# Gate products of a token-mixer layer: three PSUM readers fewer on VectorE, two copies more on ScalarE, and branch tiles issued in halves

## The chip, the cores and the metric

The program runs on one core of a Trainium2 chip. The metric is the device time of one execution in microseconds (us), lower is better; the time of a kernel is the median of its runs.

## What is computed

One layer of a hybrid decoder for 512 prompt tokens, 16 meta tokens and 8 sample tokens, in float32: a normalisation, one input projection, four token mixers A, B, C and D, the merge of the mixers, an output projection, and a mixture of experts. The change is inside the merge:

```python
gates = jax.nn.sigmoid(xn @ p['w_merge'] + p['b_merge']).reshape(b, l_len, N_BRANCH, D_MODEL)
br = jnp.stack([oa, ob, oc, od], axis=2)
proj = jnp.einsum('blnw,nwd->blnd', br, p['w_branch'])
hres = x + jnp.sum(gates * proj, axis=2) @ p['w_out']
```

`xn` has 1024 channels and 520 merged tokens; each of the four mixers has 1024 gate columns and a 256-channel output that is projected to 1024 columns.

## The kernel before

**Tiling.** Everything is transposed: channels on the 128 partitions, tokens along the row. A gate tile is 128 output columns of one mixer by 520 tokens, in two halves of `HN` = 260. `ORDER` lists the 32 tiles in the order of the mixers C, B, D, A. The first two are computed plainly; the other 30 go in 15 pairs (`PAIRS`, numbered p = 1 to 15 in the text, q = p - 1 in the code). A pair is a 2 x 2 block product (two column tiles, two token halves, two halves of the contraction) made with seven block products in place of eight, the Winograd form of Strassen's method. `product` (L833 to L855) issues product X1 to X7 of a pair, four 128x128 by 128x260 matmuls each. In the profile a matmul with its float32 operands is two records, so a product is 8 records. The weights' sums (`s1`, `s2`, and one half of the ring that is overwritten) are made by GpSimd one pair ahead (`sums`, `last_sum`); the sums of the activations (`t1` to `t4`) are made once.

**Before the change** the order of products is X1, X6, X7, X5, X2, X4, X3 (`PRODUCTS`). Each product starts its own group in one of PSUM banks 0 to 3. ScalarE copies X1 to SBUF; VectorE's `adds` then make seven additions of 128x260, each reading PSUM, in steps "U", "V", "22", "21", "12" (L2018 to L2038), and build the four quarters of the two gate tiles. ScalarE applies four sigmoids (`gates`, L1462) as the quarters are complete. After the seven products come two branch tiles (`branch_tile`, L823), each two halves of two matmuls on the mixer's output `brv`, also through banks 0 to 3; ScalarE copies each out (`projection`, a 128x520 copy, L1319). The merge (gate times projection, added to `acc`) is done by GpSimd up to pair 12 and by VectorE from there on.

**Order by hand.** Every engine's queue is written out. Between the tiles of a pair TensorE has numbered slots (`slot_of`, one after each of the seven products, 8 and 9 after the two branch tiles) with other work: in pairs 3 to 10 two pieces of the samples' attention (`sample_values`, slots 4 and 8, `VALUES`), in pairs 2 to 7 the chunked linear attention of mixer D (`gla`, table `GLA`; `pairs(r)` and `factors`, `arguments`, `keys`, `sample_states`, `chain` are its VectorE parts, and `decays` its ScalarE exponentials in pairs 3, 5 and 6). Mixer D is normalised on VectorE during pair 8 (between the adds "22" and "21"), and mixer A during pair 12; `br_ok` counts the mixers that are ready, and the first branch tile of pairs 4, 8 and 12 waits for it. The statistics products `DOS` (pair 8) and `AOS` (pair 12) feed these normalisations through a ScalarE square root and a VectorE reciprocal. `pj` counts tiles finished by TensorE, `pj_free` tiles evicted, `g_a` ScalarE's and `g_v` VectorE's steps in the pairs, `mg_used` merges done.

After pair 15 the output projection follows (`out_tile`, L1061), whose first tile uses banks 0 and 1.

## Time and profile before

| | us |
|---|---|
| median of 3 runs | 842.24 |
| lowest, highest | 838.71, 845.58 |
| span of the profiled execution | 838.6 |
| TensorE busy in the span | 793.9 |
| VectorE, ScalarE, GpSimd busy | 382.8, 225.8, 277.5 |
| pairs 1 to 15, from the first product to the first output tile | 291.9 to 593.4 |

The profile is of one execution. Its span is what the table compares with the median: no time around the span is shown beside it, and the median is 3.6 us above it, within the spread of the three runs. Start times are counted from the start of the span. A row of the timeline merges adjacent instructions of one kind; the brackets give the idle time of the engine before them and who ended it.

### The profile page before, as it was taken

Reading aid. Unit: us, or ns where it says so; the run is one execution under the profiler, and the core shown is the slowest. Engines: PE = TensorE matmul, PEld = TensorE weight load, DVE = VectorE, ACT = ScalarE, POOL = GpSimd, SP = SyncE. Lnnn points to the kernel's source line nnn. Section 1 sums busy time; section 2 is a strip of 40 time slices with the busy share of each in tenths; the row PEclk is TensorE's granted clock in tenths of the full one; section 3 lists DMA queues with packets and bytes.
Section 4 is the critical chain, followed back from the end, with each engine's and each line's share of the span. In section 5 each row is a group of like instructions: output and inputs, shape, how many; then the busy total and the mean of one; then the engine's idle time right before and its main releaser. Section 6 shows DMA issues by size and latency. Waiting matters only on the chain.

```text
span 838.6 us, 14311 instructions
## 1 busy us (share of the span) xinstructions
PE 793.9 (95%) x5314; PEld 566.9 (68%) x5314; DVE 382.8 (46%) x700; ACT 225.8 (27%) x427; POOL 277.5 (33%) x204
## 2 busy tenths in 40 slices
PE   8999999989999999899999999999999789999991
PEld 7887777666677787677776777888888544333330
DVE  4671676757478588654550411543311632031210
ACT  4222324331423635114224212421201521020110
POOL 0000421244554773236453554523000021242223
PEclk9999999999999999999999999999999989999997
DMA  9243632245555531245443461161156769999943
GB/s 367 90 147 90 214 101 77 76 143 157 163 182 186 165 120 63 77 139 164 147 156 113 156 199 64 64 214 65 51 196 257 286 237 361 391 373 376 384 164 48
DMA packets 72154, 147.23 MB, mean 176 GB/s; under 512 B 13207, under 2 KB 47016, under 8 KB 70036
## 3 DMA queue, kind: packets, MB, share of 16 engines
q1 hardware_dynamic: 65716, 135.43, 46.4%
q0 software_dynamic: 5920, 10.82, 5.1%
q8 instruction: 42, 0.69, 0.3%
q14 instruction: 28, 0.23, 0.1%
q10 hardware_dynamic: 448, 0.06, 0.1%
HBM read 137.71 MB, written 18.90 MB: 187 GB/s over the span
## 4 chain that ended last, share of the span: by engine, by line
PE 76%; DVE 10%; DMA 4%; POOL 3%; SPq 3%; issue 2%; ACT 2%; POOLq 0%; DVEq 0%; ACTq 0%
PE ps L854 21%; PE ps L578 12%; PE ps L1157 7%; PE ps L1061 7%; PE ps L823 6%; PE ps L1226 4%; PE ps L621 3%; PE ps L593 3%; DMA br<-in_w 3%; PE ps L876 2%; PE ps L923 2%; PE ps L653 2%; SPq L484 2%; POOL kv L2420 1%; PE ps L567 1%
## 5 line engine op out<-in xcount | busy, mean ns | idle before, releaser
L578 PE MATMUL ps<-xn,ring 128*128 128x268 f32 (+1 forms) x576 | 140.0, 399 | 1.0 <-ACT qb L1319 0.9
L578 PEld LDWEIGHTS ps<-xn,ring 128*128 128x128 f32 x576 | 109.3, 194 | 26.7 <-issue 3.4
L2420 POOL TENSOR_TENSOR kv<-kv,sgd 128x1024 f32<-128x1024 f32 (+1 forms) x32 | 80.8, 2536 | 121.4 <-DVE tmp L1765 70.2
L1462 ACT ACTIVATE sgt<-sgt,vec 128x260 f32<-128x260 f32 x60 | 30.2, 511 | 142.7 <-DVE sgt L2027 82.9
L2510 POOL DMA_INDIRECT out_y<-cst,gtab x24 | 37.3, 1555 | 79.7 <-DVE cst L2345 38.9
L823 PE MATMUL ps<-br,ring 128*128 128x260 f32 x256 | 61.6, 387 | 0.8 <-DVE sgt L2038 0.8
L854 PE MATMUL ps<-xn,ring 128*128 128x260 f32 x240 | 58.7, 387 | 1.0 <-ACT tmp L1319 1.0
L854 PE MATMUL ps<-xn,qb 128*128 128x260 f32 x240 | 59.1, 390 | 0.0
L1061 PE MATMUL ps<-qk,ring 128*128 128x260 f32 x256 | 56.5, 383 | 0.0
L823 PEld LDWEIGHTS ps<-br,ring 128*128 128x128 f32 x256 | 47.6, 190 | 11.3 <-issue 2.8
L1061 PEld LDWEIGHTS ps<-qk,ring 128*128 128x128 f32 x256 | 48.6, 190 | 7.8 <-issue 0.4
L854 PEld LDWEIGHTS ps<-xn,ring 128*128 128x128 f32 x240 | 44.5, 190 | 11.4 <-issue 4.8
L854 PEld LDWEIGHTS ps<-xn,qb 128*128 128x128 f32 x240 | 46.2, 194 | 7.6 <-issue 0.2
L1798 DVE TENSOR_REDUCE sgd<-kv 128x32 f32<-128x1024 f32 (+1 forms) x32 | 40.4, 1279 | 8.1 <-POOL kv L2420 8.0
L2332 DVE TENSOR_TENSOR ring<-ring,ps 128x256 f32<-128x256 f32 x12 | 5.1, 422 | 71.1 <-ACT ring L1618 71.1
L2464 POOL TENSOR_TENSOR qb<-qb,ring 128x512 f32<-128x512 f32 x15 | 19.5, 1297 | 51.6 <-PE ps L854 51.6
L2459 POOL TENSOR_TENSOR qb<-ring 128x512 f32<-128x512 f32 x15 | 22.6, 1507 | 34.5 <-PE ps L854 34.3
L2018 DVE TENSOR_TENSOR sgt<-ps,sgt 128x260 f32<-128x260 f32 x15 | 6.4, 428 | 59.1 <-PE ps L854 59.1
L621 PE MATMUL ps<-ring,xn 128*128 128x128 f32 x256 | 31.4, 285 | 0.0
L621 PEld LDWEIGHTS ps<-ring,xn 128*128 128x128 f32 x256 | 30.9, 201 | 0.6 <-ACT tmp L1319 0.3
L1972 DVE COPY_PREDICATED vtok<-cst,ps 128x1024 f32<-128x1024 int32 x16 | 20.9, 1305 | 22.4 <-PE ps L923 22.4
L593 PE MATMUL ps<-kv,ring 128*128 128x268 f32 x128 | 29.9, 392 | 1.2 <-DMA ring<-in_w_in 0.8
(474 smaller groups left out, 1448.9 us busy)
## 6 DMA issues: line engine op xcount, KB each, us to landing
ring<-in_w_mg SPq DMA_DIRECT2D x32, 640.0 KB, 4.4
kv<-in_kc SPq DMA_DIRECT2D x128, 128.0 KB, 2.1
kv<-in_vc SPq DMA_DIRECT2D x128, 128.0 KB, 2.1
ring<-in_w_in SPq DMA_DIRECT2D x24, 512.0 KB, 4.6
kv<-in_w SPq DMA_DIRECT2D x8, 1024.0 KB, 14.7
br<-in_w SPq DMA_DIRECT2D x7, 1024.0 KB, 18.6
sgd<-in_w SPq DMA_DIRECT2D x6, 1024.0 KB, 18.5
qk<-in_w SPq DMA_DIRECT2D x6, 1024.0 KB, 14.5
```

The source lines that it names most:

```text
L578: mm = pe.matmul(ps[:, 2 * (t % 2) + h, 0:hw], wsl(c, k), xnv[:, k, col0 + h * hw:col0 + (h + 1) * hw], start=(k == 0), stop=(k == KT - 1))
L593: mm = pe.matmul(ps[:, EARLY[name] + h, 0:HT], wsl(c, k), xgv[:, k, h * HT:(h + 1) * HT], start=(k == 0), stop=(k == KT - 1))
L621: pe.matmul(ps[:, 2 * (t % 2), b * P:(b + 1) * P], xnv[:, k, b * P:(b + 1) * P], wsl(c, k), start=(k == 0), stop=(k == KT - 1))
L823: mm = pe.matmul(ps[:, bk + h, 0:HN], wsl(CAT[f"G{n}{m}"], KT + k), brv[:, BR[n] + k, h * HN:(h + 1) * HN], start=(k == 0), stop=(k == 1))
L854: mm = pe.matmul(ps[:, bk, 0:HN], w[:, k * P:(k + 1) * P], x, start=(k == 0), stop=(k == 3))
L1061: mm = pe.matmul(ps[:, 2 * (m % 2) + h, 0:HN], ring[:, s0:s0 + P], acc[:, k, h * HN:(h + 1) * HN], start=(k == 0), stop=(k == KT - 1))
L1157: mm = pe.matmul(ps[rows, i % ROUNDS, :], xeT[i % (2 * ROUNDS)][:, k, rows], slot[(i // ROUNDS * 12 + k - k % 2 + g // 2) % STREAM][2 * (g ...
L1226: mm = pe.matmul(ps[rows, LAST_OUT[r][n] if last else 6 + n, :], hT[r][:, f, rows], w[g][2 * f + n], start=(f == 0), stop=(f == 1), tile_p ...
L1462: act.activation(g, g, ACT.Sigmoid, bias=vv(V_BM + 8 * "ABCD".index(n) + m + i)).then_inc(g_a, 1)
L1798: dve.tensor_reduce(row, kb.rearrange("p s (m d) -> p s m d", d=32), X, ALU.add).then_inc(k_used, 1)
L2420: pool.tensor_tensor(kb, kb, qbc[:, b:b + 1, :].to_broadcast([P, HALF // 2 + (half and u), 256]), ALU.mult)\
L2510: pool.indirect_dma_start(out=o["y"], out_offset=on_rows(to), in_=rows.rearrange("p a n -> p (a n)"), in_offset=None, bounds_check=N - 1, ...
```

## The change

Three things are changed, all inside the pairs.

1. The order of products is X1, X7, X6, X2, X5, X3, X4. X1, X6, X5 and X3 accumulate in one bank ("chain"), X7 and X4 in another ("both"), X2 stands in a third ("single"); the pairs swap the two halves of banks 0 to 3 in turn. ScalarE copies the chain bank after X1, after X6 and after X5 (`partial`), and applies the sigmoid of the last quarter from the bank itself after X3. VectorE has three additions per pair, "11", "22" and "21". So a pair has 3 additions on VectorE where there were 7, and 7 operations of 260 columns on ScalarE where there were 5.
2. The branch tiles are issued in halves: the first half of the first tile stands after the fifth product (X5 and its slot), before X3 and X4; slot 8 stands between the halves of the second tile. The waits move with them: `br_ok` and the addition "11" are waited for at the first half.
3. In the table `GLA` one step of pair 3 goes to pair 4 and one of pair 5 to pair 6. `out_tile(0)` waits for the eviction of the last branch tile `PA7` rather than of `PA6`.

The other steps of VectorE's queue keep their places; where an addition is gone, its neighbours close up (in pairs 3 to 6 with small shifts: in pair 3 `pairs(0)` and `factors(0)` now stand ahead of the first addition).

```diff
-PRODUCTS = [1, 6, 7, 5, 2, 4, 3]
+PRODUCTS = [1, 7, 6, 2, 5, 3, 4]
...
+PAIR_BANKS = [((0, 1), (2, 3)), ((2, 3), (0, 1))]
...
-BANK |= {f"P{n}{m}": 2 * (m % 2) for n, m in ORDER[2:]} | {"DOS": 6, "AOS0": 6, "AOS1": 4}
+BANK |= {f"P{n}{m + h}": PAIR_BANKS[q % 2][1 - h][0] for q, (n, m) in enumerate(PAIRS) for h in range(2)} | {"DOS": 6, "AOS0": 6, "AOS1": 4}
...
-GLA = {2: {9: "v"}, 3: {2: 0, 5: 1, 6: 2, 7: 3, 8: 4, 9: 5}, 4: {1: 6, 2: 7}, 5: {5: 8, 6: 9, 7: 10, 8: 11, 9: 12}, 6: {1: 13},
+GLA = {2: {9: "v"}, 3: {2: 0, 5: 1, 6: 2, 7: 3, 9: 4}, 4: {1: 5, 2: 6, 3: 7}, 5: {5: 8, 6: 9, 7: 10, 9: 11}, 6: {1: 12, 2: 13},
...
+            def branch_half(n, m, h):
+                for k in range(2):
+                    mm = pe.matmul(ps[:, BANK[f"P{n}{m}"] + h, 0:HN], wsl(CAT[f"G{n}{m}"], KT + k),
+                                   brv[:, BR[n] + k, h * HN:(h + 1) * HN], start=(k == 0), stop=(k == 1))
+                return mm
...
+                (chain, both), (single, _) = PAIR_BANKS[q % 2]
+                free_chain, free_single = (EV[f"P{PAIRS[q - 1][0]}{PAIRS[q - 1][1] + h}"] if q else LAST[h] for h in range(2))
                 if j == 1:
                     loaded(a)
+                    pe.wait_ge(pj_free, free_chain + 1)
+                if j == 7:
                     loaded(b)
-                    pe.wait_ge(pj_free, done01 + 1)
+                    pe.wait_ge(g_s, 4 * q + 2)
+                    pe.wait_ge(g_t, 1)
                 if j == 6:
-                    pe.wait_ge(pj_free, done23 + 1)
                     pe.wait_ge(g_s, 4 * q + 3)
-                    pe.wait_ge(g_t, 3)
+                    pe.wait_ge(g_t, 2)
+                    pe.wait_ge(g_a, 7 * q + 1)
+                if j == 2:
+                    pe.wait_ge(pj_free, free_single + 1)
                 if j == 5:
                     pe.wait_ge(g_t, 4)
-                if j == 2:
-                    pe.wait_ge(g_a, 5 * q + 1)
-                if j == 4:
-                    pe.wait_ge(g_v, 7 * q + 1)
+                    pe.wait_ge(g_a, 7 * q + 2)
                 if j == 3:
                     pe.wait_ge(g_s, 4 * q + 4)
-                    pe.wait_ge(g_v, 7 * q + 4)
-                bk = {1: 0, 6: 2, 7: 1, 5: 3, 2: 0, 4: 2, 3: 3}[j]
+                    pe.wait_ge(g_a, 7 * q + 4)
+                if j == 4:
+                    pe.wait_ge(g_t, 3)
+                    pe.wait_ge(g_v, 3 * q + 2)
+                bk = {1: chain, 6: chain, 5: chain, 3: chain, 7: both, 4: both, 2: single}[j]
...
-                    mm = pe.matmul(ps[:, bk, 0:HN], w[:, k * P:(k + 1) * P], x, start=(k == 0), stop=(k == 3))
+                    mm = pe.matmul(ps[:, bk, 0:HN], w[:, k * P:(k + 1) * P], x, start=(k == 0 and j in (1, 7, 2)), stop=(k == 3),
+                                   skip_group_check=(j in (6, 5, 3, 4)))
...
                         slot_of(p, at + 1)
-                if m == 0:
-                    pe.wait_ge(br_ok, p // 4 + 1)
-                pe.wait_ge(g_v, 7 * q + 5)
-                branch_tile(n, m)
+                    if at == 4:
+                        if m == 0:
+                            pe.wait_ge(br_ok, p // 4 + 1)
+                        pe.wait_ge(g_v, 3 * q + 1)
+                        branch_half(n, m, 0)
+                branch_half(n, m, 1).then_inc(pj, 1)
+                pe.wait_ge(g_a, 7 * q + 6)
+                branch_half(n, m + 1, 0)
                 slot_of(p, 8)
-                pe.wait_ge(g_v, 7 * q + 7)
-                branch_tile(n, m + 1)
+                pe.wait_ge(g_v, 3 * q + 3)
+                branch_half(n, m + 1, 1).then_inc(pj, 1)
                 slot_of(p, 9)
...
                 if m < 2:
-                    pe.wait_ge(pj_free, EV[f"PA{6 + m}"] + 1)
+                    pe.wait_ge(pj_free, EV["PA7"] + 1)
...
+                done = ps[:, PAIR_BANKS[q % 2][0][0], 0:HN] if (i, j) == (0, 1) else g
+                act.activation(g, done, ACT.Sigmoid, bias=vv(V_BM + 8 * "ABCD".index(n) + m + i)).then_inc(g_a, 1)
+
+            def partial(q, j, i, h):
+
+                n, m = PAIRS[q]
+                act.wait_ge(pj, AT[f"X{j}{n}{m}"] + 1)
+                act.wait_ge(mg_used, 2 * q + 1 + i)
+                act.activation(sgtv[:, i, h * HN:(h + 1) * HN], ps[:, PAIR_BANKS[q % 2][0][0], 0:HN], ACT.Copy).then_inc(g_a, 1)
...
-                act.wait_ge(g_v, 7 * q + 3)
+                partial(q, 6, 1, 0)
+                act.wait_ge(g_v, 3 * q + 1)
+                gates(q, 0, 0)
+                partial(q, 5, 1, 1)
+                act.wait_ge(g_v, 3 * q + 2)
                 gates(q, 1, 1)
-                act.wait_ge(g_v, 7 * q + 5)
-                gates(q, 0, 0)
                 if p == 6:
                     decays(DECAYS[p])
+                act.wait_ge(pj, AT[f"X3{n}{m}"] + 1)
+                gates(q, 0, 1)
                 if p == 7:
                     gla_samples()
-                act.wait_ge(g_v, 7 * q + 6)
+                act.wait_ge(g_v, 3 * q + 3)
                 gates(q, 1, 0)
-                act.wait_ge(g_v, 7 * q + 7)
-                gates(q, 0, 1)
...
-                c11, c12, c21, c22 = [sgtv[:, i, j * HN:(j + 1) * HN] for i in range(2) for j in range(2)]
-                if k == "U":
-                    dve.wait_ge(pj, AT[f"X6{n}{m}"] + 1)
-                    dve.wait_ge(g_a, 5 * q + 1)
-                    tt(c12, ps[:, 2, 0:HN], c11, ALU.add).then_inc(g_v, 1)
-                if k == "V":
+                c11, _, c21, c22 = [sgtv[:, i, j * HN:(j + 1) * HN] for i in range(2) for j in range(2)]
+                (_, both), (single, _) = PAIR_BANKS[q % 2]
+                if k == "11":
+                    dve.wait_ge(pj, AT[f"X2{n}{m}"] + 1)
+                    dve.wait_ge(g_a, 7 * q + 1)
+                    tt(c11, ps[:, single, 0:HN], c11, ALU.add).then_inc(g_v, 1)
+                if k == "22":
                     dve.wait_ge(pj, AT[f"X7{n}{m}"] + 1)
-                    dve.wait_ge(mg_used, 2 * q + 2)
-                    dve.wait_ge(g_v, 7 * q + 1)
-                    tt(c21, ps[:, 1, 0:HN], c12, ALU.add).then_inc(g_v, 1)
-                if k == "22":
-                    dve.wait_ge(pj, AT[f"X5{n}{m}"] + 1)
-                    dve.wait_ge(g_v, 7 * q + 2)
-                    tt(c22, ps[:, 3, 0:HN], c21, ALU.add).then_inc(g_v, 1)
-                    tt(c12, ps[:, 3, 0:HN], c12, ALU.add).then_inc(g_v, 1)
+                    dve.wait_ge(g_a, 7 * q + 4)
+                    tt(c22, ps[:, both, 0:HN], c22, ALU.add).then_inc(g_v, 1)
                 if k == "21":
-                    dve.wait_ge(pj, AT[f"X2{n}{m}"] + 1)
-                    tt(c11, ps[:, 0, 0:HN], c11, ALU.add).then_inc(g_v, 1)
                     dve.wait_ge(pj, AT[f"X4{n}{m}"] + 1)
-                    dve.wait_ge(g_v, 7 * q + 3)
-                    tt(c21, ps[:, 2, 0:HN], c21, ALU.add).then_inc(g_v, 1)
-                if k == "12":
-                    dve.wait_ge(pj, AT[f"X3{n}{m}"] + 1)
-                    dve.wait_ge(g_v, 7 * q + 4)
-                    tt(c12, ps[:, 3, 0:HN], c12, ALU.add).then_inc(g_v, 1)
+                    dve.wait_ge(g_a, 7 * q + 2)
+                    tt(c21, ps[:, both, 0:HN], c21, ALU.add).then_inc(g_v, 1)
...
-            adds(7, "U")
-            adds(7, "V")
+            adds(7, "11")
             dve.wait_ge(pj_free, EV["DOS"] + 1)
             link(dve.reciprocal(dsd, dsd))
             adds(7, "22")
...
                 ins = tt(brv[:, 6 + g, :], brv[:, 6 + g, :], drv[:, g, META:T], ALU.mult)
             ins.then_inc(br_ok, 1)
             adds(7, "21")
-            adds(7, "12")
...
             a_scale(0)
-            adds(11, "U")
-            adds(11, "V")
+            adds(11, "11")
             a_scale(1)
             adds(11, "22")
             a_norm(0)
             a_norm(1)
             adds(11, "21")
-            adds(11, "12")
```

## Rows read from the trace of the kernel before

**Rows 1.** The page's part 1: busy time, share of the span, instructions

```profile
PE 793.9 (95%) x5314; PEld 566.9 (68%) x5314; DVE 382.8 (46%) x700; ACT 225.8 (27%) x427; POOL 277.5 (33%) x204
```

**Rows 2.** Windows over the pairs: length, busy time of each engine, granted clock, DMA

```profile
291.90:594.70 302.80, 298.31 (x1967) 236.82 (x1968) 143.25 (x205) 89.09 (x150) 133.85 (x114) 0.99 0.38 123
350.00:594.70 244.70, 244.70 (x1684) 192.99 (x1681) 96.46 (x148) 69.03 (x122) 106.69 (x84) 1.00 0.41 131
```

**Rows 3.** Waits of TensorE: instruction, releaser, us in total, times, longest

```profile
PE ps L1121 <- DVE ring L2289: 4.2, 1, 4.2
PE ps L923 <- DVE vtok L1972: 2.3, 1, 2.3
```

**Rows 4.** Windows around two of TensorE's waits, columns as in rows 2

```profile
323.40:326.00 2.60, 2.56 (x15) 2.28 (x16) 2.53 (x4) 1.55 (x3) 1.29 (x1) 1.00 0.75 250
344.60:346.00 1.40, 1.36 (x17) 1.14 (x17) 0.63 (x2) 0.92 (x2) 0.00 (x0) 0.79 0.70 190
346.00:349.30 3.30, 3.30 (x10) 2.40 (x8) 1.29 (x1) 0.00 (x0) 0.00 (x0) 0.57 0.00 0
```

**Rows 5.** Timeline of pair 14: start, length, engine, operation, idle before

```profile
561.81 1.92 PE L854 MATMUL ps<-xn,ring 128*128 128x260 f32 x8
563.76 0.39 ACT L1522 ACTIVATE sgt<-ps 128x260 f32<-128x260 f32 x1 [1.09 <-PE ps L854]
565.52 0.43 DVE L2018 TENSOR_TENSOR sgt<-ps,sgt 128x260 f32<-128x260 f32 x1 [1.33 <-PE ps L854]
574.75 0.51 ACT L1462 ACTIVATE sgt<-sgt,vec 128x260 f32<-128x260 f32 x1 [1.24 <-DVE sgt L2038]
576.12 0.60 ACT L1319 ACTIVATE cst<-ps 128x520 f32<-128x520 f32 x1 [0.86 <-PE ps L823]
577.59 1.92 PE L854 MATMUL ps<-xn,ring 128*128 128x260 f32 x8
```

**Rows 6.** Timeline of pair 8: statistics of mixer D and its normalisation

```profile
453.71 1.92 PE L854 MATMUL ps<-xn,ring 128*128 128x260 f32 x8
461.27 3.39 DVE L2133 RECIPROCAL tmp<-tmp 128x520 f32<-128x520 f32 x1
465.37 0.75 DVE L2136 SCALAR_TENSOR_TENSOR br<-br,vec,tmp 128x520 f32<-128x520 f32 x1
467.56 0.70 DVE L2137 TENSOR_TENSOR br<-br,dr 128x520 f32<-128x520 f32 x1
468.91 1.92 PE L823 MATMUL ps<-br,ring 128*128 128x260 f32 x8
```

**Rows 7.** Timeline of pair 12: statistics of mixer A and its normalisation

```profile
530.24 1.92 PE L854 MATMUL ps<-xn,ring 128*128 128x260 f32 x8
536.05 3.39 DVE L2152 RECIPROCAL kv<-kv 128x520 f32<-128x520 f32 x1
540.15 1.42 DVE L2146 SCALAR_TENSOR_TENSOR br<-br,small,kv 128x520 f32<-128x520 f32 x2
```

**Rows 8.** Timeline of the end of pair 9: the last tile, two ScalarE copies

```profile
490.69 2.02 PE L823 MATMUL ps<-br,ring 128*128 128x260 f32 x8
490.80 0.38 ACT L1547 ACTIVATE sgd<-ps 128x256 f32<-128x256 f32 x1 [2.16 <-PE ps L876]
491.08 0.60 ACT L1319 ACTIVATE cst<-ps 128x520 f32<-128x520 f32 x1
```

**Rows 9.** Timeline of pairs 2, 3, 5, 6 and 7: the long operations

```profile
314.67 1.11 ACT L1525 ACTIVATE sgd<-sgd 128x1088 f32<-128x1088 f32 x1 [2.57 <-DVE sgd L1940]
337.67 4.43 DVE L1962 TENSOR_TENSOR tmp<-tmp,dqk 128x3072 f32<-128x3072 f32 x1
385.69 3.36 DVE L1962 TENSOR_TENSOR tmp<-tmp,dqk 128x3072 f32<-128x3072 f32 x1 [0.70 <-ACT tmp L1473]
418.19 1.91 ACT L1473 ACTIVATE tmp<-tmp 128x2048 f32<-128x2048 f32 x1
435.08 2.04 DVE L1991 TENSOR_TENSOR dv<-qb,g 128x512 f32<-128x512 f32 x1
```

More of the change, by code:

```diff
@@ L814, in gate_tile @@
                 tiled(f"G{n}{m}", HN, META, between)
-            def branch_tile(n, m):
-                name = f"P{n}{m}"
-                bk = BANK[name]
-                if AT[name] < FIRST:
-                    free(AT[name])
-                for h in range(2):
-                    for k in range(2):
-                        mm = pe.matmul(ps[:, bk + h, 0:HN], wsl(CAT[f"G{n}{m}"], KT + k),
-                                       brv[:, BR[n] + k, h * HN:(h + 1) * HN], start=(k == 0), stop=(k == 1))
-                mm.then_inc(pj, 1)
+            def branch_half(n, m, h):
[3 more added lines that the diff above has]
+                return mm
+            def branch_tile(n, m):
+                free(AT[f"P{n}{m}"])
+                branch_half(n, m, 0)
+                branch_half(n, m, 1).then_inc(pj, 1)
             def product(j, q):
@@ L830, in product @@
                 a, b = CAT[f"G{n}{m}"], CAT[f"G{n}{m + 1}"]
-                done01, done23 = (EV[f"P{PAIRS[q - 1][0]}{PAIRS[q - 1][1] + h}"] if q else LAST[h] for h in range(2))
+                (chain, both), (single, _) = PAIR_BANKS[q % 2]
+                free_chain, free_single = (EV[f"P{PAIRS[q - 1][0]}{PAIRS[q - 1][1] + h}"] if q else LAST[h] for h in range(2))
                 if j == 1:
                     loaded(a)
+                    pe.wait_ge(pj_free, free_chain + 1)
+                if j == 7:
                     loaded(b)
-                    pe.wait_ge(pj_free, done01 + 1)
+                    pe.wait_ge(g_s, 4 * q + 2)
+                    pe.wait_ge(g_t, 1)
                 if j == 6:
-                    pe.wait_ge(pj_free, done23 + 1)
                     pe.wait_ge(g_s, 4 * q + 3)
-                    pe.wait_ge(g_t, 3)
+                    pe.wait_ge(g_t, 2)
+                    pe.wait_ge(g_a, 7 * q + 1)
+                if j == 2:
+                    pe.wait_ge(pj_free, free_single + 1)
                 if j == 5:
                     pe.wait_ge(g_t, 4)
-                if j == 2:
-                    pe.wait_ge(g_a, 5 * q + 1)
-                if j == 4:
-                    pe.wait_ge(g_v, 7 * q + 1)
+                    pe.wait_ge(g_a, 7 * q + 2)
                 if j == 3:
                     pe.wait_ge(g_s, 4 * q + 4)
-                    pe.wait_ge(g_v, 7 * q + 4)
-                bk = {1: 0, 6: 2, 7: 1, 5: 3, 2: 0, 4: 2, 3: 3}[j]
+                    pe.wait_ge(g_a, 7 * q + 4)
[3 more added lines that the diff above has]
+                bk = {1: chain, 6: chain, 5: chain, 3: chain, 7: both, 4: both, 2: single}[j]
                 w = {1: half_of(a, 0), 2: half_of(a, 1), 7: half_of(b, 0), 4: half_of(b, 1), 5: s1, 6: s2, 3: s2}[j]
@@ L1548, in _ @@
                 if p == 7:
-                    act.wait_ge(g_a, 5 * q + 5)
+                    act.wait_ge(g_a, 7 * q + 7)
                     act.wait_ge(mg_used, 2 * p - 1)
@@ L2042, in b_scale @@
                 link(dve.reciprocal(bsd[:, t, :], bsd[:, t, :]))
-            adds(0, "U")
             b_scale(0)
-            adds(0, "V")
+            adds(0, "11")
             adds(0, "22")
@@ L2062, in _ @@
             arguments(0, 0)
+            arguments(0, 1)
             adds(1, "21")
-            arguments(0, 1)
-            adds(1, "12")
             arguments(0, 2)
@@ L2070, in _ @@
             sample_weights()
-            adds(2, "U")
             pairs(0)
             factors(0)
-            adds(2, "V")
+            adds(2, "11")
             adds(2, "22")
@@ L2077, in _ @@
             dve.wait_ge(msk_ok, 1)
+            pairs(2)
             adds(2, "21")
-            pairs(2)
-            adds(2, "12")
             pairs(3)
@@ L2085, in _ @@
             pairs(6)
-            adds(3, "U")
             pairs(7)
-            adds(3, "V")
+            adds(3, "11")
             arguments(1, 0)
@@ L2091, in _ @@
             arguments(1, 1)
+            arguments(1, 2)
             adds(3, "21")
-            arguments(1, 2)
-            adds(3, "12")
-            adds(4, "U")
-            adds(4, "V")
+            adds(4, "11")
             factors(1)
@@ L2100, in _ @@
             pairs(8)
+            pairs(9)
             adds(4, "21")
-            pairs(9)
-            adds(4, "12")
             pairs(10)
@@ L2108, in _ @@
             pairs(13)
-            adds(5, "U")
-            adds(5, "V")
+            adds(5, "11")
             arguments(2, 0)
@@ L2139, in _ @@
             adds(7, "21")
-            adds(7, "12")
             for q in range(8, 11):
-                for k in ("U", "V", "22", "21", "12"):
+                for k in ("11", "22", "21"):
                     adds(q, k)
@@ L2173, in _ @@
                 merge(2 * q - 23)
-                for k in ("U", "V", "22", "21", "12"):
+                for k in ("11", "22", "21"):
                     adds(q, k)
```

18 lines of the change are left out of this document (6 added, 12 removed).

## Prediction

> **What bounds the kernel now.** I read the page's busy times first: TensorE is busy 95% of the span [rows 1]. Then the windows over the pairs, where the change lies: from 291.9 to 594.7 TensorE is busy 298.31 of 302.80 us, and from 350 on it is never idle, while VectorE works less than half of the time [rows 2]. So TensorE's queue sets the end of this stretch, and the change leaves it the same matmuls. Taking four additions per pair from VectorE frees an engine that nobody waits for after 350. All that it can win is what TensorE loses today: 302.80 - 298.31 = 4.5 us idle, and a slow clock after the one long wait here. That wait is for a step of mixer D's attention on VectorE, 2.3 us [rows 3]. Behind it the granted clock reads 0.79 and then 0.57 of the full 2.4 GHz, so part of it at the lower level, 1.2 GHz [rows 4]. Lost there are 1.40 x 0.21 + 3.30 x 0.43 = 1.7 us. The ceiling of a gain is 4.5 + 1.7 = 6.2 us. What the change can cost is a new wait on TensorE, so I go through the new waits in the order of its queue.
>
> **The plain pair.** Pair 14 runs from 561.81 to 577.59, nine tiles in 15.78 us, 1.753 us for a product and 0.88 for half a branch tile [rows 5]. The same rows give the reactions: ScalarE starts its copy at 563.76, 0.20 us after the first product's end at 561.81 + 1.75, and takes 0.39 us; VectorE's addition takes 0.43, a sigmoid 0.51, the copy of a branch tile 0.60. From the pair's start:
> - X6 waits for the copy of X1, X5 for the copy of X6. Each has a whole product (1.75 us) between and needs 0.20 + 0.39. Hidden by X7 and by X2.
> - X3 waits for the copy of X5, with only the half tile (0.88 us) between. TensorE wants its weights about 0.2 us before the matmul, so the limit is 0.67; the copy needs 0.59, and about 0.05 to be seen. Hidden by a hair; I take 0 and keep 0.2 us per pair, 3 us for 15, as the upper end.
> - X4 waits for the addition "22", the second tile for the sigmoid of X3 and for "21"; each has at least 1.75 us for under 1 us of work.
> - The next X1 waits for the copy of the first branch tile. X4 ends at 13.15; "21" and a sigmoid end at 14.3, the copy at 14.9, before 15.6. Hidden.
>
> So in plain pairs the change costs and wins nothing: four additions (4 x 0.43 us) go from an idle VectorE, and two ScalarE operations of 0.39 come in beside matmuls.
>
> Here the Trainium skill speaks against the change. Trainium Architecture — The Big Picture, "The five engines, in one table", says that simple arithmetic doesn't belong on ScalarE, VectorE being up to about three times faster per element. By that the copy would take up to an estimated 1.2 us, X3 would wait some 0.7 us in every pair, and the sum would be about 11 us higher. The trace's own copy of this shape takes 0.39 us against 0.43 for the addition, so the row decides.
>
> **Pairs 4 and 6 to 10.** Slot 8 now stands ahead of the last half tile rather than of a whole tile. In pair 9 the work after slot 8 starts at 490.69, ScalarE empties the slot's result at 490.80 and copies the first branch tile from 491.08 to 491.68, that is 0.99 us after slot 8 [rows 8]. The next X1 needs that copy. Before, a whole tile hid it; now half a tile does, with its weights due after about 0.7 us. Cost 0.3 us in six pairs (3 and 5 have a step in slot 9 as cover): 1.8 us. Bounds 0 and 0.5 each.
>
> **Mixer D, pair 8.** The first half tile needs the normalised mixer and now stands ahead of X3 and X4. VectorE makes it in this order: "11" (after X2), the reciprocal, "22", four operations. From the pair's start at 453.71 [rows 6]: X1, X7, the statistics, X6 and X2 are five tiles, 8.77 us; + 0.2 + 0.35 for "11" = 9.3; + 3.39 for the reciprocal = 12.7; + 0.4 for "22" = 13.1; the four operations took 465.37 to 468.26, 2.9 us: ready at 16.0. TensorE is there after six tiles and slot 4. Before, its eight tiles and slot 4 ended at 468.91, at 15.2, so slot 4 is 15.2 - 8 x 1.753 = 1.2 us, and it arrives at 6 x 1.753 + 1.2 = 11.7. Wait: 4.3 us. Before, there was none, as "11" did not stand ahead of the reciprocal and two more products came first. Bounds: "22" needs X5's copy, so at least 0.8 + 0.4 + 2.9 - 0.2 = 3.9; at most 5.
>
> **Mixer A, pair 12.** The same with "11", the second reciprocal, "22", two operations [rows 7]: X2 ends at 7.0; 7.6; + 3.39 = 11.0; + 0.4; + 1.42 = 12.8. TensorE is there at 5 x 1.753 = 8.8. Wait: 4.0 us. Bounds 2.4 (behind X5 alone) and 4.5.
>
> **The clock after them.** No row shows these waits. After a wait of 2.3 us the clock fell, costing 1.7 us [rows 3, 4]. After the shorter one that ended at 323.4 it stayed at 1.00 [rows 4]. Both new waits are longer than 2.3, and TensorE's longest now, 4.2 us, is of their size [rows 3]. I take 1.7 us behind each, 3.4 in all; bounds 0 and 2 each.
>
> **Long operations that now stand ahead of something TensorE needs** [rows 9], with the offsets of the neighbouring tiles:
> - Pair 2: the copy of X6 stands behind the exponential (ended 315.78), which waits for VectorE; X5 needs it. About 0.9 net.
> - Pair 3: `factors(0)`, 4.43 us, now ahead of "11", which the first half tile awaits: about 2.3 us with a slow clock, in the place of today's wait of 2.3 us. Net -0.5.
> - Pair 5: `factors(1)`, 3.36 us, now starts behind "11" and slot 5 needs it: 1.1.
> - Pair 6: the exponential of 1.91 and the table loads around it now stand ahead of the sigmoid of X3, for which the second branch tile waits: 1.8.
> - Pair 7: "11" now stands ahead of `keys` and `sample_states` (whose last operation is 2.04), and slot 5 needs them: 1.5.
>
> Together 4.8 us, estimates; each is bounded by nothing and by its row's length, 0 to 10 in all. The steps of mixer D moved to the next pair cost what they did: they are the same records, and their VectorE partners are ready. SyncE's loads follow the same tiles; the last half tile's delay of 0.9 us after slot 8 is short against a pair.
>
> **The tail.** `out_tile(0)` now waits for the copy of the very last tile, 0.26 + 0.60 + 0.2 [rows 5] = 1.1 us. Bounds 0 and 1.2.
>
> **Sum.** 1.8 + 4.3 + 4.0 + 3.4 + 4.8 + 1.1 = 19.4 us. On the profiled span: 838.6 + 19.4 = 858.0. The median of the runs is 3.6 above that span: 842.2 + 19.4 = 861.6. Nothing behind the pairs takes it back: the expert weights are loaded once the merges are done.
>
> **Rivals.**
> 1. *Only the two long waits.* The clock holds and the long operations, slot 8 and the tail hide: 8.3 us, up to 15 with part of them: 850 to 857. For it: each small term is a fraction of a tile. Against it: the clock fell behind a shorter wait. 0.18.
> 2. *More slow clock.* Behind the waits of pairs 2, 6 and 7 (0.9 to 1.8 us, between the one that left the clock up and the one that did not) it falls too, 3 x 1.7 = 5 us, and X3 waits up to 3 us: 866 to 870. 0.15. The Trainium skill has such a case (TensorE: Matmul & The Clock Gate, "A second HAM failure mode: psum-queue depth-cycling"): frequent short idles between groups of matmuls that cycle through PSUM make the clock swing. The trace agrees so far only for the wait of 2.3 us.
> 3. *Not slower.* The lighter VectorE queue removes the waits of pairs 1 to 3, up to 6.2 us: 836 to 842. It takes that `br_ok` comes before X5 ends in pairs 8 and 12, four us sooner than the rows add up to. 0.05.
>
> The forecast, 857 to 866, keeps 0.62. About 1% (8.4 us) is what a measurement of this kernel can tell from no change: slower by more is over 850.7. Chances: faster 0.03, same 0.05, slower 0.92. The range for 8 in 10 is 852 to 870.
>
> **What would show it.** In the profile after: TensorE waiting some 4 us at the branch tile in pairs 8 and 12 for VectorE's normalisation; a granted clock near half behind them; pairs 13 to 15 still 15.8 us long; X1 of pair 9 waiting some 0.3 us for ScalarE; VectorE's busy time down by about 60 x 0.4 = 24 us. Wrong would be: plain pairs longer than 15.8 (the copy of X5 is not hidden), or no wait in pair 12.

## The result, and the profile after

| | before | after |
|---|---|---|
| median of the runs beside each other (4 each) | 841.73 us (838.71 to 845.58) | 861.53 us (859.65 to 865.93) |
| ratio after / before, with its 95% interval | | 1.0232 [1.0192, 1.0272] |
| span of the profiled execution | 838.6 us | 864.1 us |
| first product of the pairs to first output tile | 291.93 to 593.38, 301.45 us | 294.42 to 618.62, 324.20 us |

The changed kernel is 2.3% slower. Its profiled execution took 865.93 us and is the slowest of its four, 4.4 above their median, so the rows below show a little more loss than the median has: 2.5 us of it lie ahead of the pairs, where nothing was changed (294.42 against 291.93), and some 2.4 in pair 3 (shown further on). Over the pairs the loss is 324.20 - 301.45 = 22.75 us.

The page's part 1 of the kernel after, with the columns of [rows 1]:

```profile
PE 808.7 (94%) x5314; PEld 572.8 (66%) x5314; DVE 361.3 (42%) x640; ACT 236.8 (27%) x457; POOL 277.4 (32%) x204
```

The same 5314 matmuls. VectorE has 60 operations and 21.5 us less, ScalarE 30 operations and 11 us more: the edit did what it says. TensorE is busy for 15 us longer with the same work, 305.84 - 297.01 = 8.8 of them over the pairs (297.01 is the kernel before's busy time from 291.9 to 593.4), so a part of the loss is a slower clock and not waiting. Windows over the pairs and behind the two largest new waits, with the columns of [rows 2]:

```profile
294.40:618.60 324.20, 305.84 (x1960) 237.84 (x1960) 121.08 (x144) 99.77 (x179) 134.29 (x114) 0.97 0.37 115
479.10:481.00 1.90, 1.87 (x4) 1.50 (x5) 0.00 (x0) 0.00 (x0) 0.00 (x0) 0.50 0.12 39
481.00:484.40 3.40, 3.40 (x9) 2.66 (x8) 0.00 (x0) 0.00 (x0) 0.00 (x0) 0.51 0.00 0
560.27:562.16 1.89, 1.89 (x4) 1.51 (x5) 0.00 (x0) 0.00 (x0) 0.00 (x0) 0.50 0.04 9
562.16:566.80 4.64, 4.64 (x13) 3.71 (x12) 0.00 (x0) 0.48 (x1) 0.88 (x1) 0.56 0.00 0
```

TensorE's idle time over the pairs went from 4.5 us to 324.20 - 305.84 = 18.4, and behind both waits the granted clock reads 0.50 to 0.56, the lower level of 1.2 GHz nearly throughout. The largest of TensorE's waits in the pairs that are new or longer in the kernel after, and the one that the prediction named in pair 7, columns as in [rows 3]:

```profile
PE ps L819 <- DVE br L2131: 5.1, 1, 5.1
PE ps L819 <- DVE br L2139: 4.0, 1, 4.0
PE ps L819 <- ACT sgt L1475: 2.0, 1, 2.0
PE ps L819 <- DVE sgt L2039: 1.9, 1, 1.9
PE ps L931 <- DVE tmp L1998: 1.7, 1, 1.7
PE ps L931 <- DVE tmp L1982: 1.0, 1, 1.0
PE ps L958 <- DVE dv L2011: 0.3, 1, 0.3
```

In this order they stand in pairs 8, 12, 6, 3, 3, 5 and 7. Smaller ones stand at the first output tile (0.8) and twice in pair 2 (0.6 each). The first two are the first half tile of the branch (L819) waiting for the last operation of mixer D's and mixer A's normalisation. The 2.3 us of [rows 3] in pair 3 is gone; a new wait of 1.9 stands there, and the wait of 1.7 was one of 1.2 in the kernel before.

The timeline of pair 8 of the kernel after (start, length, engine, operation, idle before), from its start at 462.08:

```profile
471.12 0.43 DVE L2039 TENSOR_TENSOR sgt<-ps,sgt 128x260 f32<-128x260 f32 x1 [18.35 <-PE ps L861]
471.46 3.39 DVE L2127 RECIPROCAL tmp<-tmp 128x520 f32<-128x520 f32 x1
471.99 2.02 PE L861 MATMUL ps<-xn,qb 128*128 128x260 f32 x8
474.89 0.43 DVE L2043 TENSOR_TENSOR sgt<-ps,sgt 128x260 f32<-128x260 f32 x1
475.24 0.75 DVE L2130 SCALAR_TENSOR_TENSOR br<-br,vec,tmp 128x520 f32<-128x520 f32 x1
476.02 1.65 DVE L2131 TENSOR_TENSOR br<-br,dr 128x520 f32<-128x520 f32 x1
...
478.37 0.70 DVE L2131 TENSOR_TENSOR br<-br,dr 128x520 f32<-128x520 f32 x1
479.13 2.10 PE L819 MATMUL ps<-br,ring 128*128 128x260 f32 x4 [5.12 <-DVE br L2131]
481.02 3.58 PE L861 MATMUL ps<-xn,qb 128*128 128x260 f32 x8
```

This is the chain of the prediction: VectorE had stood idle for 18 us until "11", and only behind it starts the reciprocal, then "22", then four operations, and TensorE is idle for 5.12 us. The half tile then takes 2.10 us instead of 1.04, and X3 3.58 instead of 1.92: that is the clock. Pair 12 of the kernel after is the same with two operations:

```profile
554.99 3.39 DVE L2145 RECIPROCAL kv<-kv 128x520 f32<-128x520 f32 x1
558.76 1.45 DVE L2139 SCALAR_TENSOR_TENSOR br<-br,small,kv 128x520 f32<-128x520 f32 x2
560.27 2.10 PE L819 MATMUL ps<-br,ring 128*128 128x260 f32 x4 [3.96 <-DVE br L2139]
```

A plain pair is as long as before: pair 14 begins at 586.13 and pair 15 at 601.91, so 15.78 us, as in [rows 5].

**Pair by pair.** Each pair's length is the distance between the starts of its first product and the next pair's, read so in both timelines. One step of the attention (1.29 us of matmuls) moved from pair 3 to 4 and one from 5 to 6; the losses below leave that out.

| pair | before | after | loss | predicted |
|---|---|---|---|---|
| 2 | 17.83 | 18.75 | 0.92 | 0.9 |
| 3 | 31.70 | 31.00 | 0.59 | -0.5 |
| 4 | 21.23 | 22.66 | 0.14 | 0.3 |
| 5 | 24.73 | 24.69 | 1.25 | 1.1 |
| 6 | 19.94 | 23.65 | 2.42 | 1.8 + 0.3 |
| 7 | 29.93 | 30.49 | 0.56 | 1.5 + 0.3 |
| 8 | 20.29 | 28.48 | 8.19 | 4.3 + 1.7 + 0.3 |
| 9, 10, 11 | 56.24 | 56.81 | 0.57 | 0.6 |
| 12 | 15.78 | 22.98 | 7.20 | 4.0 + 1.7 |
| 13, 14 | 31.57 | 31.56 | 0 | 0 |
| 15 and the way to the output | 15.79 | 16.71 | 0.92 | 1.1 |
| sum | | | 22.75 | 19.4 |

### The profile page after: what moved, and what is told of

The parts are those of the page before. It is cut to its first block, busy times and chain, and to the rows that moved or that the text cites. A ratio compares the mean times of both kernels' runs of the same rounds, so it can differ in the third digit from the quotient of the medians.

```text
span 864.1 us, 14322 instructions
## 1 busy us (share of the span) xinstructions
PE 808.7 (94%) x5314; PEld 572.8 (66%) x5314; DVE 361.3 (42%) x640; ACT 236.8 (27%) x457; POOL 277.4 (32%) x204
## 4 chain that ended last, share of the span: by engine, by line
PE 78%; DVE 12%; POOL 3%; ACT 2%; issue 2%; DMA 2%; POOLq 0%; SPq 0%; DVEq 0%; ACTq 0%
PE ps L861 20%; PE ps L579 11%; PE ps L1169 10%; PE ps L1073 7%; PE ps L819 6%; PE ps L1238 5%; PE ps L622 3%; PE ps L594 3%; PE ps L931 2%; PE ps L884 2%; PE ps L654 2%; POOL kv L2411 1%; PE ps L1158 1%; PE ps L568 1%; DMA tmp<-in_xT 1%
## 5 line engine op out<-in xcount | busy, mean ns | idle before, releaser
L819 PE MATMUL ps<-br,ring 128*128 128x260 f32 x256 | 66.7, 398 | 13.6 <-DVE br L2131 5.1
L819 PEld LDWEIGHTS ps<-br,ring 128*128 128x128 f32 x256 | 48.1, 194 | 26.3 <-DVE br L2131 5.5
L861 PE MATMUL ps<-xn,qb 128*128 128x260 f32 x240 | 63.2, 410 | 0.0
L2039 DVE TENSOR_TENSOR sgt<-ps,sgt 128x260 f32<-128x260 f32 x15 | 6.4, 428 | 88.1 <-PE ps L861 88.1
L1475 ACT ACTIVATE sgt<-sgt,vec 128x260 f32<-128x260 f32 x45 | 23.0, 511 | 69.5 <-DVE sgt L2047 31.8
L1482 ACT ACTIVATE sgt<-ps 128x260 f32<-128x260 f32 x45 | 17.4, 386 | 83.4 <-PE ps L861 71.5
L2462 POOL TENSOR_TENSOR qb<-ring,qb 128x512 f32<-128x512 f32 x15 | 19.5, 1302 | 58.9 <-PE ps L861 58.9
L2422 POOL TENSOR_TENSOR cst<-sgt,cst 128x520 f32<-128x520 f32 x16 | 20.6, 1285 | 46.2 <-ACTq L1487 46.2
L2450 POOL TENSOR_TENSOR qb<-ring 128x512 f32<-128x512 f32 x15 | 21.9, 1459 | 41.1 <-PE ps L861 40.9
```

The costliest lines, as they stand in the source:

```text
L819: mm = pe.matmul(ps[:, BANK[f"P{n}{m}"] + h, 0:HN], wsl(CAT[f"G{n}{m}"], KT + k), brv[:, BR[n] + k, h * HN:(h + 1) * HN], start=(k == 0), ...
L861: mm = pe.matmul(ps[:, bk, 0:HN], w[:, k * P:(k + 1) * P], x, start=(k == 0 and j in (1, 7, 2)), stop=(k == 3), skip_group_check=(j in (6, ...
L1475: act.activation(g, done, ACT.Sigmoid, bias=vv(V_BM + 8 * "ABCD".index(n) + m + i)).then_inc(g_a, 1)
```

## The experiments

My theory: the loss is the early half tile, which in pairs 8 and 12 needs the normalised mixer before VectorE has it, and the slow clock behind those two waits; everything else is small. Rivals: the order on VectorE is the cause and not the place of the half tile; the clock after a wait is not decided by that wait; and the ScalarE copies cost something in every pair.

**e1_late_half_8_12.** In pairs 8 and 12 alone the first half tile goes back behind the products.

```diff
-                    if at == 4:
+                    if at == (7 if p in (8, 12) else 4):
```

> The changed kernel, with the first half tile of pairs 8 and 12 alone moved back behind X4. Theory (the loss is mainly the two waits for a mixer's normalisation and the slow clock behind them): pair 8 falls from 28.5 to about 21.3 us and pair 12 from 23.0 to about 16.6 (0.8 each stays, as X3 then waits for the copy of X5), about 14 us in all, ratio to the kernel before about 1.007. Rival (the loss is spread, from ScalarE's copies in the accumulation of every pair): most of the loss stays, ratio above 1.015.

Measured: 849.98 us, ratio 1.0121 [1.0088, 1.0154], between the 1.007 of the theory and the 1.015 of the rival. Pair 8 is 23.41 long (28.48), pair 12 17.55 (22.98), the pairs beside them as in the kernel after. So the place of the half tile in two of fifteen pairs is worth 5.1 + 5.4 = 10.5 us. Pair 8 stayed 2 us longer than I expected, since the half tile still waited there, 1.8 us, for the same operation. This wait of the edited kernel I had put at nothing:

```profile
PE ps L819 <- DVE br L2131: 1.8, 1, 1.8
```

**e2_norm_first.** The half tile stays early; VectorE normalises before it adds "11" and "22".

```diff
-            adds(7, "11")
             ...
-            adds(7, "22")
             ...
+            adds(7, "11")
+            adds(7, "22")
```

Pair 12 likewise: `a_scale(0)`, `a_scale(1)`, `a_norm(0)`, `a_norm(1)`, and then the two additions.

> The changed kernel, with VectorE's order alone changed: in pairs 8 and 12 the reciprocals and the normalisation stand ahead of the additions 11 and 22. Theory (the queue order on VectorE makes most of the wait): the waits at the half tile fall from 5.1 and 4.0 to about 2.1 and 2.0 us, pair 8 to about 22.6 us and pair 12 to about 17.9, ratio 1.010, or 1.014 if the clock still falls behind waits of 2 us. Rival (the wait is TensorE arriving too early, whatever VectorE's order): waits stay above 3.5 us, ratio above 1.018.

Measured: 851.24 us, 1.0145 [1.0103, 1.0187]; pair 8 is 21.91 long, pair 12 18.97. The timeline of its pair 8, columns as above:

```profile
462.72 3.40 DVE L2126 RECIPROCAL tmp<-tmp 128x520 f32<-128x520 f32 x1 [15.57 <-ACT tmp L1331]
468.36 0.70 DVE L2129 TENSOR_TENSOR br<-br,dr 128x520 f32<-128x520 f32 x1
468.98 0.42 DVE L2039 TENSOR_TENSOR sgt<-ps,sgt 128x260 f32<-128x260 f32 x1
469.54 1.11 PE L819 MATMUL ps<-br,ring 128*128 128x260 f32 x4 [1.15 <-DVE sgt L2039]
```

The normalised mixer is ready at 469.06, and the half tile now waits 1.15 us, and for "11" instead (L2039), because it is written to the bank that the addition "11" reads. The half tile takes 1.11 us, so the clock stayed up. In pair 12 the same wait is 2.95 us long, where I had expected 2.0, and the clock stayed up behind that one too (window behind it, columns as in [rows 2]):

```profile
547.00:551.00 4.00, 3.93 (x18) 3.44 (x19) 0.43 (x1) 1.74 (x4) 1.69 (x2) 1.00 0.01 4
```

So the ratio is that of my case with a falling clock (1.014), but not for its reason. The order on VectorE alone is worth 28.48 - 21.91 = 6.6 us in pair 8 and 4.0 in pair 12. It is the other part of the cause: the half tile is early and "11" is ahead of the reciprocal. This gain and that of e1_late_half_8_12 overlap, and can't be added.

**e3_keep_busy.** While the half tile waits in pairs 8 and 12, TensorE runs extra matmuls into a free bank (9 and 7 of them; their results are used by nothing).

```diff
+                        if p in (8, 12):
+                            pe.wait_ge(pj_free, EV["DOS" if p == 8 else "AOS1"] + 1)
+                            for _ in range(9 if p == 8 else 7):
+                                pe.matmul(ps[:, 7 if p == 8 else 5, 0:HN], ident, cst[:, 0:HN], start=True, stop=True)
```

> The changed kernel, with extra matmuls of 128x128 by 128x260 into an idle PSUM bank, results unused: 9 in pair 8 and 7 in pair 12, ahead of the wait for the mixer. They fill about 4.0 and 3.1 us of waits of 5.1 and 4.0 us and move nothing else. Theory (about 6 us of the loss is the clock that falls behind the two waits): the granted clock stays at 1.00 there, pair 8 takes about 25.7 us and pair 12 about 19.8, ratio about 1.016. Rival (the rows behind the waits are long for another reason, or the clock falls all the same): both pairs keep their length, ratio 1.023.

Measured: 853.8 us, 1.0165 [1.0132, 1.0198]; pair 8 is 25.92 long, pair 12 20.06. The half tile and X3 of pair 8 in its timeline, and a window of it around them:

```profile
472.06 1.14 PE L819 MATMUL ps<-br,ring 128*128 128x260 f32 x4 [1.18 <-DVE br L2135]
473.04 1.92 PE L861 MATMUL ps<-xn,qb 128*128 128x260 f32 x8
...
467.00:476.00 9.00, 7.82 (x36) 6.48 (x35) 4.91 (x6) 1.35 (x3) 3.91 (x3) 1.00 0.28 89
```

The half tile starts no sooner, since VectorE is as late as before; what is gone is the clock alone: half tile and X3 take 1.14 and 1.92 instead of 2.10 and 3.58, at a granted clock of 1.00. It is worth 28.48 - 25.92 = 2.6 us in pair 8 and 22.98 - 20.06 = 2.9 in pair 12. The windows after the waits say the same: 1.90 x 0.50 + 3.40 x 0.49 = 2.6, and 1.89 x 0.50 + 4.64 x 0.44 = 3.0.

**e4_no_spacer.** The half tile goes behind the products in all pairs, so that nothing stands between X5 and X3, which waits for the copy of X5.

```diff
-                    if at == 4:
+                    if at == 7:
```

> The changed kernel, with the first half tile moved behind X4 in all pairs, so nothing stands between X5 and X3. Theory (ScalarE's copy of X5 takes 0.2 + 0.39 + 0.05 us from the product's end, which the half tile hides by a hair): every plain pair is 0.8 us longer, 16.6 us for 15.8, pairs 8 and 12 lose their long waits, ratio about 1.019. Rival (the copy is not on the path): plain pairs stay at 15.8 us, ratio about 1.005.

Measured: 860.52 us, 1.0234 [1.0176, 1.0291]. What it wins in pairs 8 and 12 it loses in the others: plain pairs are 16.59 long (15.78), as expected; the time is above the 1.019 expected, which its interval takes in. From its timeline of pair 14, and its list of waits:

```profile
586.87 0.39 ACT L1482 ACTIVATE sgt<-ps 128x260 f32<-128x260 f32 x1 [0.78 <-PE ps L861]
587.40 1.99 PE L861 MATMUL ps<-xn,qb 128*128 128x260 f32 x8 [0.57 <-ACT sgt L1482]
...
PE ps L861 <- ACT sgt L1482: 9.6, 13, 2.8
```

The copy that I took as hidden by a hair costs 0.81 us per pair once its cover is gone. So it was the half tile that hid it.

**e5_tail_and_pair6.** Two small edits of the kernel after: the first output tile takes the banks that come free first, and in pair 6 ScalarE runs the exponential of 1.91 us behind the sigmoids.

```diff
-                    pe.wait_ge(pj_free, EV["PA7"] + 1)
+                    pe.wait_ge(pj_free, EV[f"PA{6 + m}"] + 1)
...
-                if p == 6:
-                    decays(DECAYS[p])
                 act.wait_ge(pj, AT[f"X3{n}{m}"] + 1)
                 gates(q, 0, 1)
+                if p == 6:
+                    decays(DECAYS[p])
```

> The changed kernel with two edits. (a) The output projection starts in banks 2 and 3, so out_tile(0) waits for PA6 as before the change. Theory (the tail's loss is the wait for the copy of the last tile): pair 15 falls from 16.7 to 15.8 us. (b) In pair 6 the exponential decays(2) goes behind the sigmoid of X3 rather than ahead of it. Theory (the 2.0 us wait in pair 6 is for that sigmoid): that wait vanishes, and one of about 1.1 us appears at the next X1, as the branch tile's copy then comes late; pair 6 takes about 22.5 us for 23.65. Rival for both: the lengths stay. Together some 2 us less than the changed kernel, too little for the ratio to tell.

Measured: 861.76 us in two runs, 1.0234 [1.0170, 1.0298]. Both places gave at least what was expected: pair 15 is 15.78 long (16.71), pair 6 21.98 (23.65, and 22.5 expected). They make 2.6 us together. Pair 3 was 2.4 shorter too, though the clock fell in it (its clock is taken up further on), and the first output tile began at 610.67 instead of 618.62, so 7.95 us earlier; yet the span is only 2.7 shorter. The other 5.2 were lost behind the pairs, where in the experts' stage TensorE waited 4.5 us for a weight load (L1238), 1.2 in the kernel before.

Whether the earlier start of the output tiles brought this or the execution did, I did not try. Two runs can't resolve 2.6 us here, so the gain of the two edits is shown in the pairs and not in the time.

**c1_wait_short and c2_wait_long.** The clock by itself: the kernel before, where in pairs 13, 14 and 15 the branch tiles also wait for an extra reciprocal on VectorE, which makes TensorE wait 1.92 or 2.92 us.

```diff
+                if p >= 13:
+                    pe.wait_ge(msk_ok, p - 11)
                 branch_tile(n, m)
...
+                dve.reciprocal(ea[:, 0:200], xnv[:, 0, META:META + 200]).then_inc(msk_ok, 1)
```

(360 columns in c2_wait_long.)

> The kernel before, with an extra reciprocal of 200 columns on VectorE at the end of pairs 13, 14 and 15, and a wait for it on TensorE ahead of their first branch tile: a wait of about 1.9 us with nothing else changed. Theory (whether the clock falls behind a wait of about 2 us is not settled by its length: pair 3 of the changed kernel fell behind 1.9 us, pair 6 did not behind 2.0): of the three pairs some fall and some do not; a pair without a fall is about 17.8 us for 15.8. Rival (the clock never falls behind a wait of 1.9 us by itself): all three read 1.00.

> The same with 360 columns, a wait of about 2.9 us in each of pairs 13, 14 and 15. Theory (waits of 3 us and more bring the clock down to half for about 4 us of matmuls each, which costs 1.7 to 3 us): each pair is 15.8 + 2.9 and 1.7 to 3 more, 20.5 to 21.7 us. Rival (the clock falls only behind longer waits): 18.8 us each, clock 1.00.

Measured, one run each: 850.52 and 853.87 us. Pairs 13 to 15 are 19.63, 17.94 and 19.63 long with the short wait, and 18.94, 20.63 and 20.63 with the long one. The branch tiles behind the wait in the timelines, first pairs 13 and 14 of c1_wait_short:

```profile
561.27 5.43 PE L823 MATMUL ps<-br,ring 128*128 128x260 f32 x16 [1.92 <-DVE ea L2178]
580.90 3.75 PE L823 MATMUL ps<-br,ring 128*128 128x260 f32 x16 [1.92 <-DVE ea L2178]
```

then the same pairs of c2_wait_long:

```profile
562.29 3.75 PE L823 MATMUL ps<-br,ring 128*128 128x260 f32 x16 [2.92 <-DVE ea L2178]
581.23 5.43 PE L823 MATMUL ps<-br,ring 128*128 128x260 f32 x16 [2.92 <-DVE ea L2178]
```

Equal work behind equal waits takes 3.75 or 5.43 us. The fall costs 1.69 us where it happens (19.63 - 17.94, 20.63 - 18.94), the same behind both waits, and it happened behind two of three waits in both kernels. The wait's length alone doesn't decide it here, and the third us of waiting cost no more clock.

**b1_pairs_first.** The kernel before with one line moved in pair 3: VectorE makes mixer D's decay differences before the two additions, so that the step behind the 2.3 us wait of [rows 3] is ready sooner.

```diff
             factors(0)
+            pairs(1)
             adds(2, "V")
             adds(2, "22")
-            pairs(1)
```

> The kernel before, with VectorE's pairs(1) ahead of the additions V and 22 in pair 3. Theory (the 2.3 us wait of the kernel before and the slow clock behind it are the order of VectorE's queue): the wait falls to about 1.1 us and the clock stays, pair 3 takes about 28.9 us for 31.7, ratio 0.997. Rival (the clock falls behind this wait too, or the additions now come late for TensorE): pair 3 above 30 us, ratio 1.000.

Measured: 838.97 us in 10 runs against 840.29 of the kernel before in 13, ratio 0.9972 [0.9944, 0.9999]. Pair 3 is 29.16 long (31.70), the wait of 2.3 us is gone from the list of waits, and the other pairs are as before. It is 0.3% faster than the kernel before, and its interval only just leaves 1 out. The theory missed the clock, though: it fell in this pair 3 all the same, behind an earlier wait of 1.20 us, behind which it had stayed at 1.00 in the kernel before. The end of that wait, and a window behind it:

```profile
332.25 1.16 PE L923 MATMUL ps<-dqk 32*128 32x128 f32 x16 [1.20 <-DVE tmp L1978]
...
333.80:338.00 4.20, 4.20 (x13) 3.32 (x13) 3.90 (x7) 1.48 (x3) 0.00 (x0) 0.59 0.00 0
```

So the moved line took away the wait and not the slow clock.

**h1_early_half_alone.** The kernel before, with nothing but the first half of the branch tile moved behind the fifth product in pairs 8 and 12.

```diff
+                    if p in (8, 12) and at == 4:
+                        pe.wait_ge(br_ok, p // 4 + 1)
+                        pe.wait_ge(g_v, 7 * q + 5)
+                        half_tile(n, m, 0)
```

> The kernel before with one part of the change alone: in pairs 8 and 12 the first half of the first branch tile is issued after the fifth product; banks, additions and all else as before. Theory (the early half tile by itself makes a wait, and the addition 11 ahead of the reciprocal makes it longer): in pair 8 the normalisation ends about 14.6 us after the pair's start and one addition follows, TensorE arrives at 11.7: a wait of about 3.2 us, in pair 12 about 3.0; with a clock fall behind each, pair 8 takes 25 to 26 us for 20.3 and pair 12 20.5 to 22 for 15.8. Rival (all of the wait comes from VectorE's new order): waits under 1 us, both pairs within 1 us of before.

Measured: 849.77 us, 1.0089 [1.0056, 1.0123]; pair 8 is 25.40 long, 5.1 more than before, pair 12 20.59, 4.8 more. The end of VectorE's work, the half tile in its pair 8, and the window behind the wait:

```profile
468.08 0.70 DVE L2150 TENSOR_TENSOR br<-br,dr 128x520 f32<-128x520 f32 x1
468.70 0.42 DVE L2044 TENSOR_TENSOR sgt<-ps,sgt 128x260 f32<-128x260 f32 x1
469.27 1.47 PE L829 MATMUL ps<-br,ring 128*128 128x260 f32 x4 [3.19 <-DVE sgt L2044]
...
469.20:473.60 4.40, 4.33 (x12) 3.51 (x13) 0.00 (x0) 0.47 (x1) 0.00 (x0) 0.61 0.44 119
```

The half tile alone, without any accumulation and with VectorE's old list, makes a wait of 3.19 us. It is an addition that ends it, 0.3 us behind the normalisation, so it is not quite the same wait as in the kernel after, but all of it stands behind the same reciprocal. The clock behind it adds 4.40 x 0.39 = 1.7 us. The early half tile alone then makes 9.9 us of the 15.4 lost in the two pairs. The other 5.5 came with the rest of the change: the waits are longer by 5.12 - 3.19 = 1.9 and (pair 12, where it is 2.89 here) 3.96 - 2.89 = 1.1 us, with "11" ahead of the reciprocal, and the slow clock behind them costs 2.6 and 2.9 us in place of 1.7 each.

**e6_best_of_change.** The change with all that the runs above taught: the late half tile in pairs 8 and 12, "11" behind the reciprocal and "22" behind the normalisation, and both edits of e5_tail_and_pair6.

> The changed kernel with what the runs point to: first half tile of pairs 8 and 12 behind X4; VectorE makes the reciprocals first, then 11, the normalisation, 22; the output projection starts in banks 2 and 3; decays(2) of pair 6 behind the sigmoid of X3. Theory: pair 8 about 21.3 us, pair 12 about 16.6, pair 6 22.0, pair 15 15.8, about 16 us less than the changed kernel with a slow clock in pair 3 and 18 without, ratio to the kernel before about 1.003 to 1.006, so still not faster. Rival (freeing VectorE wins something once the waits are gone): ratio below 0.997.

Measured: 846.98 us in 10 runs, 1.0066 [1.0037, 1.0096]: the loss is down from 2.3% to 0.7%, and it is still slower than the kernel before. Pair 8 is 21.46 long; pair 12, which I expected at 16.6, is 18.36. The timeline of its pair 12:

```profile
536.95 3.40 DVE L2145 RECIPROCAL kv<-kv 128x520 f32<-128x520 f32 x1
540.39 0.43 DVE L2039 TENSOR_TENSOR sgt<-ps,sgt 128x260 f32<-128x260 f32 x1
540.45 1.28 POOL L2450 TENSOR_TENSOR qb<-ring 128x512 f32<-128x512 f32 x1 [2.24 <-PE ps L861]
540.85 0.51 ACT L1475 ACTIVATE sgt<-sgt,vec 128x260 f32<-128x260 f32 x1 [2.27 <-DVE sgt L2039]
541.27 0.37 ACT L1482 ACTIVATE sgt<-ps 128x260 f32<-128x260 f32 x1
541.78 1.99 PE L861 MATMUL ps<-xn,qb 128*128 128x260 f32 x8 [1.42 <-POOL qb L2450]
```

The last row names GpSimd's L2450 as the releaser, but that operation makes a sum for the next pair. In e4_no_spacer the same product waited for the copy of X5 (L1482), and here that copy ends at 541.64, 0.14 ahead of the product, because it stands in ScalarE's queue behind the sigmoid of "11", and that behind the addition "11", which began at 540.39 although X2 had ended at 538.45. The wait for the reciprocal had only moved from TensorE's half tile to ScalarE's copy. X4 then waits another 0.68 us for the addition "22", which stands behind the normalisation.

## Why the prediction came out

The forecast was 861.6 us, and the median is 861.53. That is closer than its terms were, and luck has a part in it. In the profiled execution the misses, on both sides, do not cancel: the pairs and the way to the output lose 22.75 us against 19.4 of the sum. That execution is the slowest of its four, 4.4 us above their median. With pair 3 as long as in five kernels made from the changed one (28.6 us for 31.0) its loss would be an estimated 20.4 us; what the executions near the median did, no trace shows.

**Steps that were right.** In pair 12 each point of the working is in the trace, from the pair's start at 547.37: the reciprocal at 7.62 (7.6), its end at 11.0, ready at 12.8, TensorE there at 8.9 (8.8), wait 3.96 (4.0). In pair 8 the reciprocal begins at 9.4 (9.3), and TensorE arrives at 11.9 (11.7). Plain pairs cost nothing, and e4_no_spacer shows that the cover named for the copy of X5 is the real one. ScalarE's copy takes 0.37 to 0.39 us in the kernels after, VectorE's addition of the same shape 0.43, and no plain pair grew. The Trainium skill (Trainium Architecture — The Big Picture, "The five engines, in one table") has VectorE up to about three times faster per element in simple arithmetic; in this shape the trace shows nothing of that. Slot 8, pair 2, pair 5 and the tail stand within 0.2 us each of their terms.

**Mis-sized: the clock behind the two waits.** "I take 1.7 us behind each": it was 2.6 and 2.9 (e3_keep_busy), beyond my upper bound of 2. I had carried over the price of a shorter wait in another place. c1_wait_short and c2_wait_long say that 1.69 us is what a fall costs behind their waits of 1.9 and 2.9 us. Behind the waits of 4 and 5 us the clock stayed low for longer, in the kernel after and again in e5_tail_and_pair6. That the length of the wait is the reason is not shown: behind the wait of 2.3 us in pair 3, the same in four kernels, the clock cost from 1.7 us up to 10.70 x 0.48 = 5.1 us, the most in c2_wait_long (window behind it):

```profile
342.30:353.00 10.70, 10.69 (x48) 8.34 (x48) 3.62 (x5) 1.43 (x3) 1.27 (x1) 0.52 0.09 25
```

Together 2.1 us short.

**Mis-sized: mixer D's wait.** 5.1 us, not 4.3. The four operations took 2.9 us in the kernel before; after they took 3.8, as the first L2131 took 1.65 us instead of the 0.70 of [rows 6]. They had moved to a time at which GpSimd makes its sums. In the kernel before, and in e2_norm_first, none of the four begins while such a sum has more than 0.01 us left to run, and they take 0.70 to 0.76 us each. In the kernel after, in e1_late_half_8_12, e3_keep_busy, e5_tail_and_pair6 and e6_best_of_change each long one (1.65 to 1.75 us) begins while a sum runs and ends 0.55 or 0.56 us behind the end of that sum. From pair 8 of e1_late_half_8_12:

```profile
468.46 1.68 POOL L2452 TENSOR_TENSOR ring<-ring 128x512 f32<-128x512 f32 x1
469.05 1.65 DVE L2131 TENSOR_TENSOR br<-br,dr 128x520 f32<-128x520 f32 x1
```

That points to GpSimd's sums as what held VectorE up; no run took them away, so it is not tested. 0.8 us short.

**Mis-sized: pair 7, pair 3, pair 6.** Pair 7's wait for `sample_states` was 0.3 us, not 1.5: I had charged most of VectorE's delay, while the step was not needed so soon. Pair 3 came out at +0.6, not -0.5, in this execution: the clock stayed at 1.00 behind its first wait, of 1.73 us, and fell behind the later one of 1.89 at the half tile. In the five kernels made from the changed one that keep its pair 3 (all but e4_no_spacer) the clock fell behind the wait of 1.73 us instead, the wait at the half tile is gone, and the pair is 28.6 us long instead of 31.0, which would be a gain of 1.8; why is open. The window behind the first wait in e1_late_half_8_12:

```profile
331.50:335.50 4.00, 4.00 (x15) 3.31 (x12) 2.94 (x5) 0.19 (x2) 0.00 (x0) 0.57 0.00 0
```

Pair 6 lost 2.4, not 2.1: the wait for the sigmoid was 2.0 as the exponential and its table load stood ahead, and e5_tail_and_pair6 took 1.7 of it away.

**The rivals.** "More slow clock" behind the waits of pairs 2, 6 and 7 did not come: pair 6 waited 2.0 us at a granted clock of 1.00 after it. "Not slower" needed an idle VectorE to pay. e6_best_of_change is the best version of the change that was run, and it is still 0.7% slower. Its pair 12 is 2.6 us longer than before, so a still better order is not ruled out. b1_pairs_first shows what there was to win: the wait in pair 3, and it takes one moved line and not the removal of 60 operations.

Windows behind the waits at the half tile of pair 3 and in pair 6 of the kernel after, 1.9 and 2.0 us long, columns as above:

```profile
346.50:350.70 4.20, 4.20 (x12) 2.85 (x12) 1.63 (x2) 1.27 (x3) 0.91 (x1) 0.66 0.42 127
428.00:431.60 3.60, 3.60 (x27) 1.89 (x27) 0.48 (x1) 1.22 (x3) 0.03 (x1) 1.00 0.14 43
```
